# Changing the order of four pieces of work in a fused two-block fp32 network: recurrence inputs, a cross-attention eviction, MLP panel sums, the last tiles

**Profiler page.** How to read it: one execution, slowest core, us unless ns; L and a number is a source line. 1 busy time by engine, 2 the same in 40 slices (tenths; PEclk the granted TensorE clock), 3 DMA queues, 4 the chain that set the end, 5 groups by cost and what they waited for, 6 DMA issues and landing times.

```text
span 2896.9 us, 32821 instructions
## 1 busy us (share of the span) xinstructions
PE 2762.5 (95%) x12960; PEld 2154.1 (74%) x12960; DVE 1686.1 (58%) x2404; ACT 1085.9 (37%) x1618; POOL 841.9 (29%) x483
## 2 busy tenths in 40 slices
PE   6999989999998999999999999999989999999998
PEld 2686567775557888878886678787757788888887
DVE  7546645554677888873645656776446644432333
ACT  1336532223124444443325630665456322232332
POOL 2432112222225333422210214210012877622221
PEclk9999999999999999999999999999999999999999
DMA  7211022223352222246334122013212333364442
GB/s 256 95 37 30 0 80 66 66 66 130 110 182 66 80 87 73 87 138 225 134 128 138 30 66 75 26 51 100 83 37 95 110 105 110 109 235 147 150 167 105
DMA packets 248199, 295.30 MB, mean 102 GB/s; under 512 B 19415, under 2 KB 150895, under 8 KB 248047
## 3 DMA queue, kind: packets, MB, share of 16 engines
q1 hardware_dynamic: 246416, 288.81, 30.3%
q10 hardware_dynamic: 1631, 4.40, 0.4%
HBM read 240.44 MB, written 50.59 MB: 100 GB/s over the span
## 4 chain that ended last, share of the span: by engine, by line
PE 81%; DVE 9%; ACT 5%; issue 2%; DMA 2%; POOL 1%; ACTq 0%; DVEq 0%; SPq 0%; POOLq 0%
PE bank L1466 64%; PE bank L1845 2%; PE bank L1614 1%; PE bank L1573 1%; PE bank L1628 1%; PE bank L1829 1%; PE bank L1459 1%; PE bank L1797 1%; PE bank L1579 1%; DMA panel<-in_w_ada 1%; PE bank L1816 1%; DVE mixed L2225 1%; DVE uc L2690 1%; PE bank L1864 0%; PE bank L1559 0%
## 5 line engine op out<-in xcount | busy, mean ns | idle before, releaser
L1466 PE MATMUL bank<-ft_hi,panel_lo 128*128 128x512 f32 x932 | 320.3, 393 | 0.1
L1466 PE MATMUL bank<-ft,panel 128*128 128x512 f32 x416 | 202.7, 608 | 2.3 <-ACT sq_inv L3277 0.9
L1466 PEld LDWEIGHTS bank<-ft_hi,panel_lo 128*128 128x128 f32 x932 | 176.1, 189 | 37.7 <-issue 1.2
L1466 PE MATMUL bank<-panelm_hi,panelm_hi 128*128 128x512 f32 x512 | 199.5, 390 | 1.7 <-POOL panel_lo L3626 1.7
L2923 DVE TENSOR_TENSOR mlp_y<-mlp_y,bank 128x512 f32<-128x512 f32 x105 | 72.1, 687 | 130.1 <-ACT mlp_y L3570 74.5
L2524 DVE SCALAR_TENSOR_TENSOR pair_conv<-ffn_in,ffn_taps,pair_conv 128x1024 f32<-128x1024 f32 x76 | 117.0, 1540 | 43.1 <-ACT pair_conv L3409 25.0
L1974 DVE TENSOR_TENSOR panel_lo<-panel,panelm_hi 128x1024 fp32r<-128x1024 f32 x40 | 63.8, 1598 | 127.1 <-ACT panelm_hi L3035 127.0
L3721 POOL TENSOR_TENSOR ltm_vnew<-lt,masks 128x512 f32<-128x512 f32 x48 | 64.9, 1360 | 249.5 <-PE bank L1614 145.8
L1466 PE MATMUL bank<-panel_dn,panel_dn 128*128 128x512 f32 x336 | 130.9, 390 | 2.1 <-POOL panel_lo L3626 2.1
L3035 ACT ACTIVATE panelm_hi<-panel 128x1024 fp32r<-128x1024 f32 x60 | 63.5, 1061 | 169.6 <-PE bank L1466 90.3
L1466 PE MATMUL bank<-panel_lo,panelm_hi 128*128 128x512 f32 x320 | 124.6, 389 | 0.0
(11 more groups left out here) (606 smaller groups left out, 7736.3 us busy)
## 6 DMA issues: line engine op xcount, KB each, us to landing
panel<-in_w_in SPq DMA_DIRECT2D x52, 512.0 KB, 3.8
panel<-in_w_ada SPq DMA_DIRECT2D x48, 512.0 KB, 4.5
panel<-in_ffn_w_up SPq DMA_DIRECT2D x44, 512.0 KB, 4.4
panel<-in_w_mlp_out SPq DMA_DIRECT2D x40, 512.0 KB, 4.5
panel<-hid SPq DMA_DIRECT2D x34, 512.0 KB, 5.7
panel<-in_w_mlp_in SPq DMA_DIRECT2D x32, 512.0 KB, 4.4
hid<-mlp_y SPq DMA_DIRECT2D x60, 256.0 KB, 2.0
panel<-in_ffn_w_down SPq DMA_DIRECT2D x28, 512.0 KB, 4.3
```

The costliest lines, as they stand in the source:

```text
L1466: m = te.matmul(ps, a, b, start=(start and j == 0), stop=(stop and j == len(pairs) - 1))
```

**Timings so far.**

- time, median of 3 runs: 2891.52 us (2886.35 to 2897.11)
- profiled execution, its own time: 2898.15 us
- its span: 2896.9 us
- PE busy: 2762.5 us, 95%
- DVE busy: 1686.1 us, 58%
- ACT busy: 1085.9 us, 37%
- POOL busy: 841.9 us, 29%
- granted TensorE clock, mean: 0.984
- chain that ended last: PE 81%, DVE 9%, ACT 5%

**Reference program.**

```python
xn = rmsnorm(h, norm_mix_g)
q, k, v, u, y = split(xn @ w_in)               # u, y: 512 channels each
attn = dilated_mixture_attention(rope(q), rope(k), v)
uc = centred_depthwise_conv(u, conv_w, conv_b)   # 4 taps
# bidirectional_rglru(uc), for z = forward, backward:
r = sigmoid(uc_blocks @ a_w[z] + a_b[z])
i = sigmoid(uc_blocks @ x_w[z] + x_b[z])
log_a = -8 * r * softplus(-lam[z])
a, b = exp(log_a), sqrt(-expm1(2 * log_a)) * (i * uc)
h_z[t] = a[t] * h_z[t - 1] + b[t]
rec = (h_forward + h_backward) * gelu(y)
h = h + concat(attn, rec) @ w_out
h = h + cross_attention(rmsnorm(h), rmsnorm(mem)) @ w_co
h = h + square(relu(rmsnorm(h) @ w_mlp_in)) @ w_mlp_out
out = rmsnorm(h, norm_final_g)
```

**Modification.** Four reorderings; no operation is added or taken away. First, the unit order of the recurrence stage: both products of the next chunk's panel for u (`rg(i + 1, 0, 0)` and `rg(i + 1, 0, 1)`) come before `rglru(i)`, and with the second of them VectorE's convolution of chunk `i + 1` comes before its scans of chunk `i`. Second, in cross-attention VectorE's eviction to the low half becomes a unit of its own (`c_weighed`), two steps behind `c_weigh`, which stays on TensorE and ScalarE. Third, `in_split_sums(1)` comes before `feature_sums(1)`. Fourth, the last tiles 6 and 7 of the MLP's second product are finished one after the other.

```diff
--- before.py
+++ after.py
@@ -41,6 +41,7 @@
 NFF2 = 4096 // P
 AHEAD = 2
 C_AHEAD = 5
+AHEAD_RG = 2
 SLOTS = 6
 SPLITS = 3
 WIDE = ("rg", "v", "rq", "rk", "w_out", "cq")
@@ -653,15 +654,16 @@
     for g in range(2):
         rg(0, g, first[g], 1)
     for i in range(4):
-        for g in range(2 if i else 0):
-            for h in range(HALVES):
-                rg(i, g, first[g], h)
+        for g, h in [(g, h) for g in range(2) for h in range(HALVES)][AHEAD_RG:] if i else ():
+            rg(i, g, first[g], h)
 
         if i < 3:
             first = rg_panels(i + 1)
         else:
             first = [k.panel("v", (0, k0), rows_of(w_in2, k0 * P, 2 * P, 1024, BANK), True) for k0 in range(0, KD, 2)]
         k.unit("ahead", used=first[0])
+        for h in range(AHEAD_RG if i < 3 else 0):
+            rg(i + 1, 0, first[0], h)
         for z in range(2):
             for ty in range(2):
                 for h in range(HALVES):
@@ -773,6 +775,9 @@
         k.banks.take(("c_weigh", i, u), (6, 7))
         k.unit("c_weigh", i, u, 2 * i + u // NT, u // 4 % 2)
 
+    def c_weighed(i, u):
+        k.unit("c_weighed", i, u, 2 * i + u // NT, u // 4 % 2)
+
     made = [k.panel("w_co", (0, h, k0), rows_of(d["w_co_2"][0], k0 * P, 2 * P, h * BANK, BANK), True)
             for k0 in range(0, CROSS, 2) for h in range(HALVES)]
     for i in range(CROSS // 2):
@@ -794,9 +799,14 @@
                 c_weigh(i, u - 5)
             elif u == 1 and i:
                 c_weigh(i - 1, 2 * NT - 4)
+            if u % 4 == 3 and u > 4:
+                c_weighed(i, u - 7)
+            elif u == 3 and i:
+                c_weighed(i - 1, 2 * NT - 4)
             if i == 1 and u in (2, 5, 8, 11):
                 k.unit("ahead", used=made[u // 3])
     c_weigh(CROSS // 2 - 1, 2 * NT - 4)
+    c_weighed(CROSS // 2 - 1, 2 * NT - 4)
     f1, a1 = feats("norm_mlp", (0, 1, 2, 3), ring), applies("norm_mlp", (0, 1, 2, 3))
     f2, a2 = feats("norm_mlp", (4, 5), (2, 3, 4, 5)), applies("norm_mlp", (4, 5))
     f3, a3 = feats("norm_mlp", (6, 7), (0, 1, 2, 3, 4, 5)), applies("norm_mlp", (6, 7))
@@ -831,11 +841,11 @@
     for step in f3:
         step()
     k.unit("in_split", 1)
+    k.unit("in_split_sums", 1)
     k.unit("feature_sums", 1)
     for i in range(2):
         whole(i, 1)
     k.unit("squared_whole")
-    k.unit("in_split_sums", 1)
     outs = []
     for m in range(1, NPAIRS):
         if m < NPAIRS - 1:
@@ -876,7 +886,7 @@
         k.hid_with[ph], k.last_use[ph] = pw[1], len(k.order) - 1
         for step in between.get((group, k0), ()):
             step()
-    for tiles in ((4, 5), (6, 7)):
+    for tiles in ((4, 5), (6,), (7,)):
         for h in range(HALVES):
             k.unit("mlp_last", h, tiles, outs[-2:], used=outs[-1][4][1])
         norm_start(k, "norm_final", tiles)
@@ -2879,7 +2889,7 @@
         evict(dve.tensor_copy(k.p_tc[hf][:, :, tile(u % 4)],
                               v.bank("c_turn", i, u)[:, 0:2 * P].rearrange("p (a b) -> p a b", a=2)), "c_turn", i, u)
 
-    def c_weigh(i, u0, head, hf):
+    def c_weighed(i, u0, head, hf):
         v.wait_ge(*v.filled("c_weigh", i, u0))
         hi, lo = k.mix_co
         v.wait_ge("co_hi", i, u0)
@@ -2972,7 +2982,7 @@
                norm_features=norm_features, final=final, project=project, to_tokens=to_tokens, decay_gates=decay_gates,
                delta_start=delta_start, delta=delta, gla_gates=gla_gates, gla=gla, ffn_taps=ffn_taps, ffn_edges=ffn_edges, up=up, down=down,
                rg_params=rg_params, rg_in=rg_in, rglru=rglru, angles=angles, masks=masks, score=score, weigh=weigh, merge=merge,
-               merged=merged, out_turn=out_turn, c_score=c_score, c_finish=c_finish, c_turn=c_turn, c_weigh=c_weigh,
+               merged=merged, out_turn=out_turn, c_score=c_score, c_finish=c_finish, c_turn=c_turn, c_weighed=c_weighed,
                feature_sums=feature_sums, squared_whole=squared_whole, mlp_pair=mlp_pair, mlp_out=mlp_out,
                mlp_last=mlp_last))
```

**Outcome.** Run time went up by 0.94%.

The changed kernel took 2920.41 us (2913.0 to 2923.9, 6 runs) against 2892.44 us (2886.35 to 2897.11, 6 runs): a ratio of 1.0094, 95% interval 1.0077 to 1.0111, so it is slower, by 28.0 us. On the page of the profile after, the span has grown while TensorE's busy time has not (2762.5 us before): the time is waiting. VectorE has 12 instructions more (2404 before): the last two tiles, finished one by one, need their Newton steps (the iteration for the reciprocal square root of a norm) twice, so the change is not quite a pure reordering.

The account below looks back on a forecast made before the run. TensorE, busy nearly throughout the recurrence stage, would be held by a new loop through VectorE's low half: 27 (loop) + 7 (clock) - 7 (MLP sums) - 3 (cross-attention) = +24 us, forecast 2914 us, range 2898 to 2928.

Parts of the forecast that it names:

- A new loop of about 41 us, over 31 before; the values' product 27 us later: Recurrence stage: products ahead wait for VectorE's late low half, 22 + 1.2 + 11 + 7.1 = 41 us a chunk; about +27 us.
- Three pauses in which the granted clock falls add about 7 us: Recurrence stage: TensorE stands still about 12 us a chunk, the granted clock falls, matmuls behind three pauses slow; about +7 us.
- At most the 5.5 us that TensorE waited for the convolution come back: Recurrence stage: TensorE loses only 5.5 us, all waiting for the convolution; drawing products ahead gives back at most that.
- The earlier MLP sums give 7 us: MLP: the earlier sums remove TensorE's wait of 6.2 us and the slow clock after it, about -7 us.
- Cross-attention gives 3 us: Cross-attention: VectorE's wait is shortened, but most waits there are for ScalarE's scores (10.1 us), so -3 us.
- The last two tiles one after the other: 0: Last two MLP tiles: splitting saves one of two final scalings, but VectorE finishes tile 6 while tile 7 waits: 0.
- the large term: Recurrence stage: the new loop, +27 us, together with the lower granted clock after its three pauses, about +7 us.

**Why the prediction was right, and where it was not.**

The main cause of the slowdown is a loop that the new order of the recurrence stage closes. Each engine works through its units in order, and VectorE makes the low half of the next chunk's weight panel at a unit that follows the recurrence of the chunk before. With the two input products placed ahead of the chunk's gates, TensorE reaches them before that low half exists, and the gates, which the next recurrence needs, stand behind them. A chunk then takes 43 to 44 us instead of 30 to 32, and TensorE waits 36.3 us for low halves between 1570 and 2400 us, where it waited 4.6 us before. With the old order of this stage alone put back the kernel took 2888.61 instead of 2920.41 us: the reordering costs 31.8 us. With the new order kept and only the halves of the next panel made before the recurrence it took 2891.55 us: the loop is the cause, not the convolution in front of the scans, which that kernel keeps.

Point by point:

- *A new loop of about 41 us, over 31 before; the values' product 27 us later.* Right. In the trace the recurrence ends 43.9 and 43.3 us apart: 1.2 us for the low half, 12.6 to 12.8 us for the two products, 6.9 us for the gates, and 22.4 us from the end of the gates to the end of the recurrence, forecast at 22. The stage is 29.2 us longer. The step beyond the forecast is mostly the two products, put at 11 us. The forecast's own sum was loose: three rounds of its loop of 41.3 us and a last low half, from the end of the first convolution at 1588.75 us, put the values' product at 1714 us, 24 us later and not 27.
- *Three pauses in which the granted clock falls add about 7 us.* Right in kind, a little large. 48 matmuls took 11.18 us at full clock and 12.60 and 12.81 us after the pauses; the 180 behind the last pause took 43.23 us, where 180 at 0.228 us (24 matmuls of the same trace took 5.47 us) would be 41.1. That is about 1.4 + 1.6 + 2.1 = 5.1 us, the last an estimate; the first two are already in the 29.2 us. Of the three pauses, forecast at 12 us each, two are 12.7 and 13.5 us and the last is 4.6 us, since the gates of the last chunk stand in front of it and not behind.
- *At most the 5.5 us that TensorE waited for the convolution come back.* None did. Those waits are gone, but nothing is left of the gain even with the loop broken by making the low half early: the stage then takes 101.1 us against 100.9 us in the kernel before. There the values' product waits 5.2 us for banks of the last gates, whose sigmoids ScalarE can start only when the recurrence of the chunk before has ended, and in front of that recurrence's scans now stand the convolution (4.8 us) and the low half (1.1 us).
- *The earlier MLP sums give 7 us.* Wrong; this is the term that failed. TensorE's wait of 6.2 us for GpSimd's sums went, but the stretch that it lay in took 295.6 us after, 295.7 us before and 295.5 us with the sums put back: in its place stand new waits of 3.8 us for an eviction by ScalarE and 2.1 us for VectorE's low halves. The prediction took the wait's removal for a gain without asking what GpSimd's work would now run beside. VectorE's four low halves took 14.28 us beside it, 8.90 us without; VectorE's squares and the store of the first products came later, ScalarE's next split waited for that store, and behind it in ScalarE's order stood the eviction for which TensorE waited 3.8 us. The Trainium skill's page "SBUF — State Buffer", section "SBUF: two separate sides", says that a VectorE operation with two SBUF inputs and a GpSimd operation that reads SBUF share a port pair: whichever starts first holds it for its whole length, and the other waits. The trace agrees in the main. VectorE's 8.90 us and four GpSimd sums add up to 15.3 us with the 6.37 us that those sums took before, partly beside VectorE's squares, and to 14.1 us with four times the 1.29 us of the one that ran while VectorE stood idle; together the low halves took 14.28 us and the sums 13.22 us.
- *Cross-attention gives 3 us.* Too small: by the traces that stage is 6.1 us shorter (45.85 instead of 51.92 us); no run undoes this part alone. VectorE stood idle 17.0 us before the eight evictions and now 2.2 us, and ScalarE's exponentials wait 2.6 us for VectorE's row minima instead of 6.8; the 10.1 us that TensorE waited for ScalarE's weights, which the prediction took as a floor, halved to 5.1 us, and its wait for VectorE's copies of them fell from 1.8 to 0.7 us.
- *The last two tiles one after the other: 0.* It costs 1.2 us by the traces; no run undoes it alone. Before, 9.5 us passed from the end of the last matmul to the end of the span (2887.4 to 2896.9 us), now 10.7 us (2909.9 to 2920.6 us). The chain there is VectorE's work with ScalarE's squares in between: 6.8 us for tiles 4 and 5, then 6.1 us for tile 6 and 6.1 us for tile 7, and what a pair of tiles shares, above all the 12 Newton steps of about 0.2 us, is done twice. The three small parts add up to 4.9 us of gain by the traces, against the 5.1 us measured with the recurrence order put back.

The total was met, 2914 us forecast and 2920.41 us measured, because the large term was right to about 2 us (34 us forecast for the loop and its clock, 31.8 us measured). That it came so near is in part luck: the MLP sums were put 7 us too good, cross-attention 3 us and the large term 2 us too bad, and these offset each other. That large term came from asking, for the moved products, which engine makes their operand and at which unit of its own order.

**What to carry to other kernels.**

Where engines work in order, moving a consumer earlier on one engine can cost time unless the making of its operand moves too: here 31.8 us, and with the operand moved as well still no gain. Look up where the maker's unit now stands, and whether a later step of the same engine hangs on the consumer, for then a loop is closed. A wait of a few us that a reordering removes can come back elsewhere, as 6.2 us came back here as 5.9: ask what the work put into it runs beside, and follow that work to the next transfer. Splitting the last step into smaller pieces did not help here, where the engine that finishes them had no time to spare.

**What the runs showed of the hardware.**

VectorE and GpSimd, both with operands in SBUF, slowed each other much as if they took turns: a VectorE operation of 1.22 us took 3.32 us beside a GpSimd one, and a GpSimd sum of 1.29 us took 3.33 us beside VectorE's work. Pauses of TensorE cost it time again in the matmuls behind them, and the longer pauses did not cost more: 1.4 and 1.6 us after 12.7 and 13.5 us, about 2.1 us after 4.6 us (estimated, as above). In the first of these pauses the granted clock was 0.50 from 1620 to 1630 us; TensorE started again at 1629.64 us, and the clock was 0.73 in the mean from 1630 to 1635 us and 1.00 from 1635 us on to 1640.
